# Rows of 4096 bytes in place of 8192 in a weight stream on eight cores

### What does this kernel compute?

```python
for l in range(DEPTH):
    h = rmsnorm(x, norm_mix[l])
    if l % 2 == 0:        # six projections of 512 columns, recurrence and convolution
        z = h @ even_w_in[e]
        ...
        mix = jnp.concatenate([o_a, o_b], axis=-1) @ even_w_out[e]
    else:                 # sliding-window attention
        mix = swa_sink_attention(h, swa_w_qkv[o], swa_b_qkv[o], swa_sinks[o], swa_w_o[o], swa_b_o[o])
    x = x + mix
    x = x + memory_cross_attention(rmsnorm(x, norm_xattn[l]), memn, xattn_w_q[l], xattn_w_kv[l], xattn_w_o[l])
    x = x + swiglu_ffn(rmsnorm(x, norm_ffn[l]), ffn_w_in[l], ffn_w_out[l])   # 1024 -> 2 x 2816 -> 1024
return rmsnorm(x, norm_final)
```

### Which lines change?

A unit of four tiles lies in memory as two parts of two tiles each, and a part has the order partition, tile, column. The transfer reads both parts with one issue into the same place in SBUF. Units of one or two tiles are one part, as before. The order of the data in SBUF, the number of transfers and the bytes are the same.

```diff
@@ trunk_kernel, SyncE, unit(u)
                 if u >= LANDINGS:
                     wait_landed(sp, u - LANDINGS)
-                src = a["stream"][offset:offset + P * kt * N].rearrange("(p k n) -> p k n", p=P, k=kt)
-                sp.dma_start(home(u)[:, 0:kt], src).then_inc(w_landed[u % LANDINGS], 16)
+                parts = (kt + 1) // 2
+                src = a["stream"][offset:offset + P * kt * N].rearrange("(q p k n) -> p q k n", q=parts, p=P, n=N)
+                dst = home(u)[:, 0:kt].rearrange("p (q k) n -> p q k n", q=parts)
+                sp.dma_start(dst, src).then_inc(w_landed[u % LANDINGS], 16)
@@ kernel, on the host
         tiles = blocks[name].reshape(-1, P, N)[sum(kts[:n]):sum(kts[:n + 1])]
-        stream.append(tiles.transpose(1, 0, 2).reshape(-1))
+        parts = (kts[n] + 1) // 2
+        stream.append(tiles.reshape(parts, -1, P, N).transpose(0, 2, 1, 3).reshape(-1))
```

### What does the profiler show before the change?

How to read it: one execution, slowest core, us unless ns; L and a number is a source line. 1 busy time by engine, 2 the same in 40 slices (tenths; PEclk the granted TensorE clock), 3 DMA queues, 4 the chain that set the end, 5 groups by cost and what they waited for, 6 DMA issues and landing times.

```text
span 451.4 us, 7871 instructions; the slowest of 8 cores (449.5 to 451.4 us)
## 1 busy us (share of the span) xinstructions
PE 438.0 (97%) x2727; PEld 332.3 (74%) x2727; DVE 256.2 (57%) x390; ACT 220.4 (49%) x330; POOL 29.2 (6%) x30
## 2 busy tenths in 40 slices
PE   8999999999999999999999999999999899999994
PEld 8889988679985588887888888845564675666662
DVE  3856799999986566688999979422320101100001
ACT  4884886732436366669877768224413211211100
POOL 0010204213100000000000000010100000000000
PEclk9999999999999999999999999999999999999999
DMA  6899998897479997899989999999999989999980
GB/s 182 238 335 347 332 346 274 246 343 240 171 203 314 352 343 271 290 304 334 347 285 324 327 338 334 340 343 346 346 349 320 341 300 324 330 351 341 345 296 24
DMA packets 21366, 136.75 MB, mean 303 GB/s; under 512 B 2376, under 2 KB 3144, under 8 KB 5840
## 3 DMA queue, kind: packets, MB, share of 16 engines
q1 hardware_dynamic: 21184, 136.12, 90.5%
q10 hardware_dynamic: 144, 0.13, 0.1%
HBM read 135.97 MB, written 0.26 MB: 302 GB/s over the span
## 4 chain that ended last, share of the span: by engine, by line
PE 75%; DMA 9%; DVE 7%; issue 4%; ACT 3%; POOLq 0%; DVEq 0%; SPq 0%; POOL 0%; ACTq 0%
PE gemm_ps L658 21%; PE gemm_ps L637 9%; PE gemm_ps L639 9%; PE gemm_ps L638 9%; DMA w_raw<-in_stream 7%; PE gemm_ps L662 5%; PE aux_ps L590 4%; DMA w_extra<-in_stream 2%; DVE conv_y L1777 2%; PE gemm_ps L632 2%; PE gemm_ps L633 2%; PE aux_ps L753 2%; PE gemm_ps L634 2%; PE aux_ps L1031 2%; PE gemm_ps L689 2%
## 5 line engine op out<-in xcount | busy, mean ns | idle before, releaser
L469 DVE TENSOR_TENSOR w_low<-w_raw,w_hi 128x2048 fp32r<-128x2048 f32 (+2 forms) x39 | 82.6, 2124 | 14.7 <-ACT w_hi L460 14.6
L460 ACT ACTIVATE w_hi<-w_raw 128x2048 fp32r<-128x2048 f32 (+2 forms) x39 | 69.0, 1781 | 14.5 <-DMA w_raw<-in_stream 10.1
L637 PE MATMUL gemm_ps<-w_hi,a_hi 128*128 128x512 f32 x120 | 48.8, 407 | 0.9 <-DVE w_extra_low L469 0.7
L639 PE MATMUL gemm_ps<-w_hi,a_lo 128*128 128x512 f32 x120 | 47.0, 392 | 0.0
L658 PE MATMUL gemm_ps<-w_raw,a_full 128*64 128x256 f32 x368 | 43.8, 384 | 0.0
L469 DVE TENSOR_TENSOR w_extra_low<-w_extra,w_hi 128x2048 fp32r<-128x2048 f32 (+1 forms) x18 | 39.0, 2169 | 4.6 <-ACT w_hi L460 4.6
L1777 DVE SCALAR_TENSOR_TENSOR conv_y<-arena,vec,conv_y 128x128 f32<-128x128 f32 x120 | 37.4, 388 | 0.1
L658 PEld LDWEIGHTS gemm_ps<-w_raw,a_full 128*64 128x64 f32 x368 | 25.0, 137 | 14.1 <-issue 2.5
L460 ACT ACTIVATE w_hi<-w_extra 128x2048 fp32r<-128x2048 f32 (+1 forms) x18 | 32.7, 1820 | 3.3 <-PE gemm_ps L639 3.3
L2139 POOL TENSOR_TENSOR stat<-stat,minus_half 128x1 f32<-128x1 f32 (+2 forms) x11 | 11.2, 1016 | 352.2 <-DVE stat L1921 161.3
L637 PEld LDWEIGHTS gemm_ps<-w_hi,a_hi 128*128 128x128 f32 x120 | 22.5, 188 | 6.7 <-issue 2.4
(11 more groups left out here) (267 smaller groups left out, 830.5 us busy)
## 6 DMA issues: line engine op xcount, KB each, us to landing
w_raw<-in_stream SPq DMA_DIRECT2D x73, 1024.0 KB, 12.7
w_extra<-in_stream SPq DMA_DIRECT2D x35, 1024.0 KB, 11.0
w_late<-in_stream SPq DMA_DIRECT2D x12, 1024.0 KB, 21.4
w_raw<-in_stream SPq DMA_DIRECT2D x4, 512.0 KB, 12.2
xt_raw<-in_x_feat SPq DMA_DIRECT2D x3, 512.0 KB, 9.6
w_extra<-in_stream SPq DMA_DIRECT2D x3, 512.0 KB, 6.7
mem_tok<-in_mem SPq DMA_DIRECT2D x1, 1024.0 KB, 27.0
xt_raw<-in_x_feat SPq DMA_DIRECT2D x2, 256.0 KB, 3.9
```

Source lines behind the costliest of these rows:

```text
L460: nc.scalar.activation(w_hi[:, pair, 0:kt], home(u)[:, 0:kt], ACT.Copy).then_inc(w_hi_ready, 1)
L469: nc.vector.tensor_tensor(low(u)[:, 0:kt], home(u)[:, 0:kt], w_hi[:, pair, 0:kt].bitcast(F32), ALU.subtract).then_inc(w_lo_ready, 1)
L637: nc.tensor.matmul(o, hi(k), w_hi[:, slot, n], start=first, stop=False)
L639: mm = nc.tensor.matmul(o, lo(k), w_hi[:, slot, n], start=False, stop=last)
```

### How long did it take before?

| | |
|---|---|
| time, median of 3 | 454.77 us |
| time of the profiled execution | 452.98 us |
| its span on the slowest core | 451.4 us |
| spans of the eight cores | 449.5 to 451.4 us |
| TensorE busy | 438.0 us (97%) |
| VectorE, ScalarE busy | 256.2 us (57%), 220.4 us (49%) |
| packets, bytes | 21,366, 136.75 MB |
| packets under 8 KB | 5,840 |
| share of the 16 DMA engines in the queue of SyncE | 90.5% |

### Faster or slower?

Run time went up by 1.2%.

The kernel with rows of 4096 bytes took 460.53 us (median of five; four of them from 460.23 to 460.68) against 454.77 us before: ratio 1.0119, 95% interval 1.0103 to 1.0136 (the two medians divided give 1.0127, inside it). In some executions a die runs at a lower granted clock (here in one of the five, 513.16 us); they are left out of all ratios, and of the medians of the experiments. The cores' spans, 449.5 to 451.4 us before, now lie between 454.6 and 458.9 us. The direction is the same; the size differs between the two timings. The later one was on chip 9; which chip the first one used is not on record.

What follows compares the result with a forecast made beforehand. TensorE and, from about 280 us, the DMA engines were taken as near their limit. A loss of 0.8 to 1.6 us, absorbed by slack, and small landing delays left +0.2 us: 455.0 us, range 452.3 to 459.5 us.

Steps and rivals of the forecast that it cites:

- What bounds the kernel: Whole kernel: TensorE near its limit, 75% of the chain of waits, and the DMA engines near theirs from about 280 us.
- The slack: End of the kernel: last transfers land before TensorE wants them at 442.0 and 443.8 us, leaving 2 to 3 us.
- The cost of a packet: 120 units of 1 MB: an estimated 2 to 4 ns per packet, so two of 4 KB take 0.5 to 1% longer.
- The evidence for a cheap packet: Last unit, already with rows of 4096 bytes: 409 GB/s of full use against 343 before, so no sign of dear packets.
- Where the loss is counted: Saturated stretch of 160 us: it ends 0.8 to 1.6 us later, which the 2 to 3 us at the end absorbs.
- The landings on the chain: Near 47 us and 200 us: a transfer lands 0.1 to 0.3 us later, or a little earlier.
- The slow side: Saturated stretch: a packet costing 15 ns adds 4%, 6 us, of which 4 us pass the slack: 459 us; slower 0.33.

### Why was the prediction wrong?

The main cause: each DMA packet has a cost of its own, 9 ns by the median durations of packets of 2048, 4096 and 8192 bytes, and 11.6 ns by the mean durations before and after. With 11.6 ns the 15,360 packets added make 178 us of packet time, 11 us for each of the 16 engines; measured over all eight cores, an engine was busy for 426.2 us in place of 412.6 us. The DMA queue had 2 to 3 us of slack at the end, and TensorE then waited 5.8 us before its last five groups of matmuls. That it is the number of packets was shown by placing the two halves of a row next to each other in memory, still as two packets, which left the time as the change's (456.02 against 456.41 us on one chip, 452.67 us before), and by rows of 2048 bytes, four packets for each of 8192 bytes, which cost 2.99%.

- **What bounds the kernel.** The prediction had TensorE as the limit, with the DMA full from about 280 us on and 2 to 3 us of slack at the end. The slack was right: with rows of 4096 bytes in the last 23 of the 129 units alone, the rate from 380 to 430 us fell by 2.8% and the time didn't move (452.8 us against 452.7 us).
- **The cost of a packet: the step that failed first.** It was put at 2 to 4 ns, with the remark that "the rows bound it poorly". The rows that the prediction read don't bound it, but the trace they come from does, if the packets are sorted by size: there the median packet takes 84 ns at 2048 bytes, 159 at 4096 and 309 at 8192, a line with 9 ns at zero. Twice 4096 bytes is 318 ns, 2.9% more than one of 8192, and 3.0% by the means.
- **The evidence for a cheap packet.** 409 GB/s of full use at 438 us, where a half unit landed, was taken as a sign that rows of 4096 bytes are no slower. It shows only that few engines were at work: a packet of 8192 bytes at its median duration also moves at 16 x 8192 / 309 = 424 GB/s, and in that stretch the packets of 8192 bytes took 309 ns each, against a mean of 380 ns from 380 to 430 us. The prediction named this reading and still drew the small cost.
- **Where the loss is counted: the step that failed second.** The loss was summed over 160 us and said to be absorbed; what came before was to matter only through two landings on the chain. In fact the kernel is 2.0 MB, 6.1 us of DMA, behind at 368 us. From there, before, 136.75 - 113.3 = 23.4 MB at 341.8 GB/s take 68.5 us; after, 136.75 - 111.4 = 25.4 MB at 327.6 GB/s take 77.5 us. 9 us later, less 2 to 3 us of slack, gives 6 to 7 us; the medians differ by 5.8 us, and in the two profiles TensorE ended 7.5 us later on the slowest core. The only breathing space between, the drop of the DMA share to 0.90 (mean of the cores) near 368 us, was too short to pay it back. With rows of 4096 bytes in the first 106 units alone the time rose by 1.9 us.
- **The landings on the chain.** Each of the two, near 47 us and 200 us, was put at 0.1 to 0.3 us later. The first came 0.5 us later (47.45 against 46.96 us), and behind the second the kernel was still 0.5 us late.
- **The slow side.** A cost of 15 ns for each packet was priced at 4% of the rate and 459 us. The 4% is about what the rate lost between the two first traces (341.8 to 327.6 GB/s). The time was 460.53 us, past the range, which ended at 459.5 us: the debt from before 280 us was missing from that sum.
- **What stays open.** In a second timing, on chip 9, the change cost 0.77% and not 1.19%. The rate from 380 to 430 us was 331.9 GB/s there and 327.6 in the first timing, and the engines' mean busy time 420.8 us against 426.2 us. Why the first timing lost more is not known; it may be the chip.

The same sum, made for every kernel from the means of its cores, comes within 1 us of each measured difference: bytes moved by 368 us, what is left at the rate from 380 to 430 us, less the 68.5 us that it takes before, less 2 to 3 us of slack.

| rows of 4096 bytes, unless said otherwise | moved by 368 us | rate, GB/s | later by this sum | measured |
|---|---|---|---|---|
| the change, first timing | 111.4 MB | 327.6 | 6 to 7 us | 5.8 us |
| the change, chip 9 | 112.1 MB | 331.9 | 3 to 4 us | 3.7 us |
| both halves of a row side by side, chip 9 | 112.0 MB | 330.3 | 3 to 4 us | 3.3 us |
| both halves of a row side by side, chip 7 | 112.2 MB | 332.4 | 2 to 3 us | 2.4 us |
| first 106 units alone, chip 7 | 112.3 MB | 336.8 | 1 to 2 us | 1.9 us |
| last 23 units alone, chip 7 | 113.3 MB | 332.4 | 0 us | 0.1 us |
| rows of 2048 bytes, chip 7 | 110.1 MB | 318.5 | 12 to 13 us | 13.8 us |

SyncE's issuing, 15% of the chain after and 0% before, is not what the runs point to. An issue takes 0.33 to 0.37 us where nothing holds it, and up to 7.4 us after (up to 8.1 us before, early in the kernel). But from 280 to 430 us the share of the DMA engines is 1.00: SyncE stood behind full engines. With rows of 4096 bytes in the last 23 units alone, the issues of those units grew too (two that began at 397.36 us took 7.88 us together, before 2.06 us from 396.26 us), and the time stayed. No run changed the issuing by itself, so this is argued and not shown.

### What carries over to other kernels?

Price a change of row length by the packets' own durations, sorted by size, in the trace at hand: here 9 ns and 0.0366 ns per byte in the medians; in the measured rates, halving 8 KB rows cost 3 to 4%, and quartering them 7%. Then carry bytes and not stretches: compare what has been moved at the last moment at which the queue runs dry with what must still land, and set the sum against the slack at the end, once for the whole kernel. Here a queue that was 91% busy and had 2 to 3 us of slack couldn't take 3%, though the compute engine was 97% busy.

### What did the runs show of the hardware?

- The saturated rate of a core with all eight streaming was 341.8 GB/s with rows of 8192 bytes, 327.6 to 332.4 with 4096, and 319 with 2048. The Trainium skill, "HBM Reference", Specifications (TRN2), puts a core's share at about 358 GB/s when both cores of a pair stream; the means from 380 to 430 us stay under it at each length.
- Two rows of a partition half a megabyte apart in memory were read as fast as two with 256 bytes between them: 456.41 and 456.02 us, with intervals of 0.14%.
- The change's ratio to the kernel before was 1.0119 (1.0103 to 1.0136) in one timing and 1.0077 (1.0064 to 1.0091) in another, on chip 9.
- When the engines ran out of work, packets got faster: in the trace of before, over all cores, the mean packet of 8192 bytes took 380 ns from 380 to 430 us, 318 ns in the stretch from 437 us and 309 ns in that from 438 us. So a rate seen in a draining queue tells nothing of the rate in a full one.
